# Reordering the opening of an eight-core hybrid attention and state-space layer

## What was changed

The row products on TensorE (`ada_rows`) are called apart from the sums over partitions (`ada_turn`), two of them earlier. The weight tile of load 4 is split ahead of the first tile's convolution instead of after the softplus. The second row pair of the first tile comes after the fourth sum; the second tile is projected whole after the first. The takes of tiles 0 and 2 stand ahead of the taps of tiles 3 and 5, tile 2's turn stands in the middle of tile 5's projection, and the statistics of block 1's x start one tile later. Gate rows are loaded two tiles of the load order earlier.

```diff
@@ -82,9 +82,9 @@
 
 TAKE_DT = [4] + [1] * (NB - 2) + [0]
 
-X_STATS = [{0: 0, 1: 1, 2: 2, 3: 3} if b else {3: 0, 4: 1, 5: 2, 6: 3} for b in range(NB)]
+X_STATS = [{0: (0,), 1: (1,), 2: (2,), 3: (3,)} if b else {4: (0,), 5: (1,), 6: (2, 3)} for b in range(NB)]
 X_MOMENTS = [4 if b else 6 for b in range(NB)]
-X_SCALE = [{5: (0,), 7: (1, 2, 3)} if b else {6: (0, 1), 7: (2, 3)} for b in range(NB)]
+X_SCALE = [{5: (0,), 7: (1, 2, 3)} if b else {6: (0,), 7: (1, 2, 3)} for b in range(NB)]
 
 
 def plan():
@@ -207,7 +207,7 @@
 
 
     if 2 <= n <= 5:
-        return {2: [], 3: TILES[0:1], 4: TILES[1:2], 5: TILES[2:4]}[n]
+        return {2: [], 3: TILES[0:1], 4: TILES[1:2], 5: TILES[3:4]}[n]
     keys = [due(n, 3 if TILES[n][1] == LAST and TILES[n][3] == 3 else 2)]
     return [key for key in keys if key and key[3] != 1 and not (key[1] == LAST and TILES[n][3] == 2)]
 
@@ -620,8 +620,8 @@
                         pre_load(PRE_AT[TILE[key] - 4])
                     if TILE[key] - 7 in PRE_AT:
                         pre_store(PRE_AT[TILE[key] - 7])
-                    if TILE[key] - 3 in GATE_AT:
-                        load_gate_row(GATE_AT[TILE[key] - 3])
+                    if TILE[key] - 1 in GATE_AT:
+                        load_gate_row(GATE_AT[TILE[key] - 1])
                 if key[0] == "x" and key[2:] == (0, 3) and 0 < key[1] < LAST:
 
                     sp.wait_ge(*ht_filled.at(KT * (key[1] + 1)))
@@ -675,7 +675,6 @@
 
             def ada_turn(i):
 
-                ada_rows(i)
                 pe.wait_ge(ada_sum, i + 1)
                 ada_sums(bank_o, 8 * i + 4, th[:, i % 2, :])
 
@@ -880,32 +879,39 @@
             pe.wait_ge(*xn_ready.at(NT))
             for k in range(3):
                 first_turn(k)
+            ada_rows(0)
             ada_turn(0)
             first_turn(3)
             first_turn(4)
+            ada_rows(1)
             ada_turn(1)
             project_dt(0, pair(0))
+            ada_rows(2)
             project(TILES[0], 0, 0, pair(0))
             ada_turn(2)
             first_turn(5)
             first_turn(6)
             project_dt(0, pair(1))
-            project(TILES[0], 0, 0, pair(1))
+            ada_rows(3)
             first_turn(7)
             ada_turn(3)
+            project(TILES[0], 0, 0, pair(1))
             project_dt(0, pair(2))
             project(TILES[0], 0, 0, pair(2))
-            project(TILES[1], 0, 0, range(4))
             project_dt(0, pair(3))
             project(TILES[0], 0, 0, pair(3))
-            project(TILES[1], 0, 0, range(4, KT))
+            project(TILES[1], 0, 0)
 
             for b in range(NB):
                 for p, key in enumerate(block_tiles(b)):
                     n = TILE[key]
                     g, t = key[2:]
 
-                    if n >= STAGED:
+                    if n == 5:
+                        project(key, 0, 0, range(4))
+                        turn(TILES[2])
+                        project(key, 0, 0, range(4, KT))
+                    elif n >= STAGED:
                         project(key, b, OWN0 - 4 if t == 1 else 0)
                     if b == 0 and p == TAKE_DT[b]:
                         turn_dt(b)
@@ -1104,6 +1110,8 @@
                     act.activation(h_hi[0][:, k, :], hf[:, k % 2, :], ACT.Copy).then_inc(*hhi_ready.done())
                 if i > 1:
                     split(i)
+                if i == 3:
+                    split(4)
 
             def filled(key):
                 act.wait_ge(*unit_filled.at(UNIT[key] + 1))
@@ -1265,7 +1273,7 @@
                         decay_weights(0)
                     if former and not gate_first(n):
                         conv_tanh(TILES[n - 1])
-                    if n != 2:
+                    if n not in (0, 2):
                         next_split(key)
                     if n - 1 in PRE_AT:
                         pre_high(PRE_AT[n - 1])
@@ -1774,7 +1782,9 @@
                     if b == 0 and p == TAKE_DT[b]:
                         take_dt(b)
                         take(TILES[1])
-                    if b == 0 and p == TAKE_DT[b] + 1:
+                    if n == 3:
+                        take(TILES[0])
+                    if n == 5:
                         take(TILES[2])
                     conv_taps(key)
                     if n == 0:
@@ -1782,7 +1792,7 @@
                     if former and not (n in (1, 2) or gate_first(n)):
                         conv_gate(TILES[n - 1])
                     for tile in turning(n):
-                        if not (b == 0 and (p == TAKE_DT[b] or tile == TILES[2])):
+                        if tile not in TILES[0:2]:
                             take(tile)
                     if due(n, 3) and due(n, 3)[3] == 5:
                         add_state(*due(n, 3)[1:3])
@@ -1795,8 +1805,8 @@
                         dve.tensor_tensor(gate_bc[:, cols], bank_y[:, :], bias_bc[:, cols], ALU.add
                                           ).then_inc(*gaterow_ready.done())
                     if b < LAST:
-                        if p in X_STATS[b]:
-                            x_stats(b + 1, X_STATS[b][p])
+                        for tt in X_STATS[b].get(p, ()):
+                            x_stats(b + 1, tt)
                         if p == X_MOMENTS[b]:
                             x_moments(b + 1)
                         for tt in X_SCALE[b].get(p, ()):
@@ -2046,7 +2056,7 @@
             for i in range(3):
                 h_low(0, 2 * i)
                 h_low(0, 2 * i + 1)
-            for l in (2, 3):
+            for l in (2, 3, 4):
                 split(l)
 
             def gate(s):
@@ -2078,7 +2088,8 @@
             for b in range(NB):
                 for p, key in enumerate(block_tiles(b)):
                     g, t = key[2:]
-                    next_split(key)
+                    if TILE[key]:
+                        next_split(key)
                     if TILE[key] - 1 in PRE_AT:
                         pre_low(PRE_AT[TILE[key] - 1])
```

## The computation

```python
shift, scale, gate = split(silu(c) @ w_ada + b_ada, 3)
h = standardize(x) * (1 + scale) + shift
q, k, v, g_attn, z, xbc, dt_raw, g_merge = split(h @ w_in)
xbc = silu(causal_depthwise_conv(xbc, conv_w, conv_b))     # 4 taps
...
dt = softplus(dt_raw + dt_bias)
y_ssd = ssd_chunked_scan(xs, dt, -exp(a_log), bm, cm) + xs * d_skip
y_ssd = gated_rms_norm(y_ssd * silu(z)) ; y_attn = windowed_attention(q, k, v, sinks) * silu(g_attn)
mixed = g_a * (y_attn @ w_br_attn) + g_s * (y_ssd @ w_br_ssd)
out = standardize(alpha * x + gate * (mixed @ w_out)) * ln_g + ln_b
```

## Where the time went without the edit

| | before |
|---|---|
| median time of 3 runs (lowest, highest) | 937.78 us (934.47, 941.98) |
| profiled execution, its own time | 940.41 us |
| its span on the slowest core (8 cores: 918.8 to 938.4) | 938.4 us |
| mean granted TensorE clock, cores 0-3 / 4-7 (medians) | 0.984 / 0.967 |
| PE busy | 895.2 us (95%) |
| DVE busy | 604.5 us (64%) |
| ACT busy | 384.2 us (41%) |
| POOL busy | 358.2 us (38%) |
| PE busy from 62 to 112 us | 43.27 of 50 us |
| PE busy from 112 to 200 us | 88.00 of 88 us |
| HBM traffic | 221 GB/s over the span |

### Its profile

How to read it: one execution, slowest core, us unless ns; L and a number is a source line. 1 busy time by engine, 2 the same in 40 slices (tenths; PEclk the granted TensorE clock), 3 DMA queues, 4 the chain that set the end, 5 groups by cost and what they waited for, 6 DMA issues and landing times.

```text
span 938.4 us, 13195 instructions; the slowest of 8 cores (918.8 to 938.4 us)
## 1 busy us (share of the span) xinstructions
PE 895.2 (95%) x4796; PEld 752.9 (80%) x4796; DVE 604.5 (64%) x1175; ACT 384.2 (41%) x697; POOL 358.2 (38%) x202
## 2 busy tenths in 40 slices
PE   2797999999999999999999999999999999999996
PEld 2676788787787687787777898888888889999995
DVE  5778765586775676775675733774674775655856
ACT  2463454433353543433252343433523424444561
POOL 0442354322343313243210662362461642532773
PEclk9998999998999988999999999999999999999988
DMA  8998574899996999995845456456364369587462
GB/s 256 330 312 278 203 251 158 279 320 278 299 277 189 321 283 326 306 245 187 266 159 144 129 182 219 112 173 210 112 206 156 111 203 307 165 264 230 139 203 85
DMA packets 66879, 208.13 MB, mean 222 GB/s; under 512 B 6752, under 2 KB 16256, under 8 KB 66816
## 3 DMA queue, kind: packets, MB, share of 16 engines
q1 hardware_dynamic: 58448, 203.08, 68.1%
q10 hardware_dynamic: 8368, 4.23, 1.6%
HBM read 166.35 MB, written 40.93 MB: 221 GB/s over the span
## 4 chain that ended last, share of the span: by engine, by line
PE 83%; DVE 8%; DMA 4%; ACT 2%; issue 2%; SPq 2%; DVEq 0%; ACTq 0%
PE ubank L692 20%; PE ubank L694 19%; PE ubank L693 19%; PE bank_o L763 5%; PE bank_x L749 3%; DMA ada_w<-w_ada 2%; PE ubank L793 2%; PE ubank L794 2%; PE ubank L795 2%; DVE conv L1576 1%; PE bank_y L862 1%; DMA gate_row<-w_ada 1%; PE bank_y L656 1%; DVE dtmp L1530 1%; DMA w_raw<-w_tiles 1%
## 5 line engine op out<-in xcount | busy, mean ns | idle before, releaser
L692 PE MATMUL ubank<-h_hi,w_hi 128*128 128x512 f32 (+3 forms) x944 | 353.9, 375 | 3.2 <-POOL w_lo L2026 1.7
L694 PE MATMUL ubank<-h_hi,w_lo 128*128 128x512 f32 (+3 forms) x944 | 342.9, 363 | 0.0
L693 PE MATMUL ubank<-h_lo,w_hi 128*128 128x512 f32 (+3 forms) x944 | 342.4, 363 | 0.0
L2026 POOL TENSOR_TENSOR w_lo<-w_raw,w_hi 128x1024 fp32r<-128x1024 f32 x88 | 209.8, 2394 | 281.7 <-ACT w_hi L1054 281.7
L692 PEld LDWEIGHTS ubank<-h_hi,w_hi 128*128 128x128 f32 x944 | 183.4, 194 | 32.0 <-issue 5.5
L693 PEld LDWEIGHTS ubank<-h_lo,w_hi 128*128 128x128 f32 x944 | 183.3, 194 | 27.1 <-issue 3.2
L694 PEld LDWEIGHTS ubank<-h_hi,w_lo 128*128 128x128 f32 x944 | 183.0, 194 | 26.7
L1576 DVE SCALAR_TENSOR_TENSOR conv<-ubank,prm,conv 128x509 f32<-128x509 f32 (+2 forms) x192 | 143.7, 749 | 36.1 <-ACT hist L1212 29.4
L1207 ACT ACTIVATE conv<-ubank,prm 128x512 f32<-128x512 f32 x64 | 49.7, 777 | 206.1 <-PE ubank L694 202.9
L1054 ACT ACTIVATE w_hi<-w_raw 128x1024 fp32r<-128x1024 f32 x88 | 91.9, 1054 | 19.7 <-DMA w_raw<-w_tiles 19.7
L2036 POOL TENSOR_TENSOR pre_lo<-pre_raw,pre_hi 128x1024 fp32r<-128x1024 f32 x18 | 43.1, 2395 | 109.5 <-ACT pre_hi L1063 109.5
(11 more groups left out here) (239 smaller groups left out, 1271.5 us busy)
## 6 DMA issues: line engine op xcount, KB each, us to landing
w_raw<-w_tiles SPq DMA_DIRECT2D x88, 512.0 KB, 3.7
w_hi<-w_parts SPq DMA_DIRECT2D x78, 512.0 KB, 5.4
w_lo<-w_parts SPq DMA_DIRECT2D x78, 512.0 KB, 6.5
w_parts<-w_hi SPq DMA_DIRECT2D x20, 512.0 KB, 2.9
w_parts<-w_lo SPq DMA_DIRECT2D x20, 512.0 KB, 4.1
pre_raw<-w_tiles SPq DMA_DIRECT2D x18, 512.0 KB, 7.0
w_parts<-pre_hi SPq DMA_DIRECT2D x18, 512.0 KB, 8.0
w_parts<-pre_lo SPq DMA_DIRECT2D x18, 512.0 KB, 9.0
```

The lines of the kernel that those rows point to most:

```text
L692: pe.matmul(out_ap, a_hi, m_hi, start=first, stop=False)
L693: pe.matmul(out_ap, a_hi, m_lo, start=False, stop=False)
L694: return pe.matmul(out_ap, a_lo, m_hi, start=False, stop=last)
L2026: pool.tensor_tensor(w_lo[:, l % SLOTS, 0:n], w_raw[:, l % SLOTS, 0:n], w_hi[:, l % SLOTS, 0:n].bitcast(F32), ALU.subtract).then_inc(*lo_r ...
```

## Forecast, written ahead of the run

VectorE's one order was taken to set the pace in the opening, with TensorE busy almost without a break from 112 us on. The earlier take's 3.6 us was the whole sum, for 934 us, between 929 and 939 us.

## Measured

Faster: a run takes 0.63% less time than it did.

The changed kernel takes 0.9937 of the time of the one before (95% interval 0.9916 to 0.9959): 931.59 us against 940.36 us, medians of 22 runs each. By the ratio that is 5.9 us less, with an interval of 3.9 to 7.9 us. Executions in which one half of the chip ran at a lower granted clock are left out of the ratio, and the profiled one of the kernel before was such an execution (medians of the two halves 0.984 and 0.967, after the change 0.995 and 0.994), so neither the medians, which lie 8.8 us apart, nor the two profiled executions are to be subtracted from one another. What can be compared is the opening, core by core.

What follows compares the result with a forecast made beforehand.

Steps and rivals of the forecast that it cites:

- What starts tile 6 earlier arrives at the end almost whole: TensorE is busy almost without a break from 112 us on, so an earlier tile 6 shortens the kernel almost equally.
- TensorE waits for VectorE's order, so an earlier take is an earlier tile 6: Opening: TensorE waits 4.3 us for the first take; moved ahead of taps and gate, it ends at 78.9 instead of 81.7 us.
- The third take sets tile 6 at 88.3 us, 3.6 us earlier: VectorE ends the third take at 87.9 us; TensorE turns tile 3, starting tile 6 at 88.3 us against 91.87.
- The early split removes the 1.6 us: TensorE's 1.6 us wait for a weight's low part goes, but some 1.5 us of moved matmuls keep tile 3 no earlier.
- The shift and scale sum hangs on VectorE's chain and does not move with the row products: Opening: moving the row products on TensorE leaves the time of this sum unchanged, because VectorE's chain sets it.
- The clock as the way to end slower: TensorE's clock stays low over 74 matmuls before tile 3, adding some 15 us, about 949 us; slower by over 1%: 0.06.
- The statistics come out just in time: The statistics, pushed into fewer tiles on VectorE, are ready just in time for the ninth tile.
- Earlier gate rows are worth under 1 us: Loading the gate rows earlier gains under 1 us.

Runs made afterwards that it cites:

- the low parts behind the running sums: Changed kernel plus one GpSimd wait: low parts from load 5 on start after VectorE's running sums of block 0; ratio to before 0.9921, 923.12 us.

## Afterwards

### Why the prediction was right, and where its sum was short

The kernel got faster by 5.9 us by the ratio of its times (0.9937, interval 3.9 to 7.9 us); the medians are 931.59 us and 940.36 us. The forecast was 934 us in a range of 929 to 939 us, from a gain of 3.6 us against 937.78 us. The direction and the range hold, the gain was set too low, and its 3.6 us belong to one part of the change alone. That the time came so near is in part luck: the sum lacked 1.6 us for the change and 0.7 us against it, and started from a median of three runs that lay 2.6 us below that of 22.

The main cause of what was measured is that TensorE and VectorE no longer wait for each other in the opening as they did. VectorE takes tile 0's transpose out of its bank ahead of three taps and a gate, TensorE transposes ("turns") tile 2 in the middle of tile 5's matmuls, and one pair of statistics of the next block's x (1.2 us) moved behind the third take. With these three edits alone the turn of tile 6 on TensorE comes 47.55 us after VectorE's first sum of the softplus, against 51.13 us before: 3.6 us. Before, VectorE waited 1.6 to 2.6 us for the turn of tile 2 at the third take; with the edits it waits on no core. The shares of the three were not measured apart.

The second cause is that GpSimd's low part of the fifth weight tile no longer falls on VectorE's small multiplies. Putting only that split back into the changed kernel moves the turn of tile 6 from 45.95 to 47.58 us after the softplus sum: 1.6 us. Together 5.2 us. The later statistics take 0.7 us back right behind it, so that at the turn of tile 7 the gain is 4.5 us (57.48 to 52.98 us after the softplus sum). It lies inside the interval of the kernel's time.

- **What starts tile 6 earlier arrives at the end almost whole.** Not shown. TensorE was busy 88.00 of the 88 us from 112 to 200 us in both kernels, but 0.7 us of 5.2 went at the turn of tile 7, and behind it the cores differ by more than the gain: from there to the end of the span it took 798.9 to 802.6 us before on cores 0 to 3, and 795.6 to 812.1 us after on all eight.
- **TensorE waits for VectorE's order, so an earlier take is an earlier tile 6.** Right. In the kernel with only the takes, turns and statistics moved, the first take started 16.96 us after the softplus sum; the forecast's 78.9 us for its end comes to that.
- **The third take sets tile 6 at 88.3 us, 3.6 us earlier.** Right for those edits alone, which measured 3.6 us. For the whole change it was 5.2 us after the softplus sum.
- **"The early split removes the 1.6 us", which the moved matmuls use up, so it is worth nothing.** This is the step that failed. The wait of 1.6 us did vanish and did gain nothing by itself, but the split did something else that the sum left out. Before, the low part on GpSimd ran from 62.22 to 64.57 us, across two multiplies of 32x256 on VectorE, which took 2.78 us; moved away, they took 0.60 us on all eight cores. Of the 2.2 us, 0.8 came back as a wait for ScalarE's tanh of tile 0. VectorE was treated as a fixed sequence whose operations cost what they had cost, when 2.78 us for work that a neighbouring row does in 0.47 us was the sign that the length was not its own. With the split alone moved, the turn of tile 6 came 2.2 us earlier in the median of the cores (0.8 to 3.9 us).
- **The shift and scale sum hangs on VectorE's chain and does not move with the row products.** Only in part. Before the change TensorE reached the fourth sum 0.6 to 2.0 us after VectorE's partial product on five of eight cores, so there the sum hung on TensorE; after it on three, by 1.0 us. For what follows it made no difference that shows: from that partial product to the softplus sum it took 15.92 us before (15.12 to 16.69) and 15.88 us after (15.10 to 16.98).
- **The clock as the way to end slower.** It did occur, small. Of the 20 matmuls from the fourth sum to the last dt rows 7 to 13 ran at the lower level on every core; of the 26 before, none did. On core 5 the granted clock from 46 to 54 us was 1.00 before and 0.79 after the change. In the second of these stretches the matmuls behind the fourth sum took 0.39 us (the level of 2.4 GHz), then 0.63 us (that of 1.2 GHz) from 49.11 to 51.67 us, then 0.39 us again; ahead of it stood row sums of one column, transposes and waits. On core 5 and three more it cost nothing that shows: their softplus sum came 15.04 to 15.10 us after the fourth sum, and 15.01 to 15.14 us on four cores of the kernel with the late split put back, which had the same opening and no slow matmul there. On the other four cores it came after 15.95 to 16.55 us. It did not stay down over 74 matmuls, and the 15 us did not come. (The 15 us come from the starts, 0.43 and 0.23 us apart; 74 times the difference of 0.63 and 0.40 us would be 17 us, as the matmuls overlap.)
- **The clock as a gain.** The forecast had no term for it. Before the change TensorE's clock fell to 1.2 GHz at the end of its 4.3 us wait for the first take and stood there for 6.8 us on seven cores, mostly under the matmuls of tile 5; in the changed kernel that wait is gone, and the clock fell there on no core. The one core that had only 3.4 us of it before came to the turn of tile 3 0.6 to 1.0 us earlier than the others. This is a part of the 3.6 us and not on top of it.

The windows view of core 5 before the change, then after it, 46 to 54 us (busy us and instructions of PE, PEld, DVE, ACT and POOL, granted clock, DMA share, GB/s):

```profile
46.00:54.00 8.00, 8.00 (x43) 6.39 (x43) 3.95 (x9) 3.47 (x6) 4.84 (x3) 1.00 0.96 270
```

```profile
46.00:54.00 8.00, 7.78 (x36) 5.65 (x35) 5.55 (x10) 5.12 (x8) 4.61 (x4) 0.79 0.90 247
```

The further points:

- **The statistics come out just in time.** They came 0.5 us late: the transpose of block 1's x waited that long for the scaling, and the turn of tile 7 followed that of tile 6 after 7.03 us instead of 6.34 us.
- **Earlier gate rows are worth under 1 us.** Not tried apart, and a gain of that size does not stand out from the scatter of the cores.

What stays open is the difference between 4.5 us in the opening and the 5.9 us of the ratio; no run isolates 1.4 us of 930, and the interval holds both.

What the rows show of GpSimd and VectorE has a rule behind it. The Trainium skill ("SBUF — State Buffer", section "Who interferes with whom") has the two share a pair of ports and says of it: "it's an exclusive lock". By that page the lock concerns a VectorE instruction with two SBUF inputs, beside a GpSimd instruction that reads SBUF, and copies and multiplies by a scalar when they run in a two-port mode, while one with at most one SBUF input outside these modes goes free. The rows agree on each kind: the scans (1.35 us free, 5.66 us held) and sums (0.51 and 2.65 us), which have two inputs in SBUF, and the multiplies by a column (0.60 and 2.78 us) were held, and the taps with one input in PSUM kept 2.32 us.

For the matmuls of 0.63 and 0.39 us, which start 0.43 and 0.23 us apart, the Trainium skill ("TensorE: Matmul & The Clock Gate", section "Part 1: The HAM clock gate") gives 1.2 GHz as the level of an idle or cold array and 2.4 GHz as that of a busy one. The trace agrees: the starts of matmuls of 512 columns lie nearly twice as far apart at the lower level.

### What to carry to other kernels

Before moving work off a critical chain, compare each short VectorE operation on it with the same operation elsewhere in the trace: 2.78 us for two multiplies that take 0.60 us elsewhere, or 2.65 us for three 32x1 sums that take 0.51 us, is a reason to look for a GpSimd operation that ends at the same time. If there is one, the cure is its place, not fewer VectorE instructions. Moving that operation by a few microseconds can shift the hold onto another small one, so end the GpSimd work in a gap of VectorE or beside operations that read PSUM. Where one engine's program order feeds another engine's single buffer, put the operation that frees the buffer first, and check that what moves behind it has slack.

### What the runs showed of the hardware

- A GpSimd subtraction of 128x1024, 2.35 us where VectorE did not hold it up, held a single VectorE operation for its whole length: the longest of sixteen scans on the slowest core of the kernel before took 2.552 us where the median is 0.388 us. The GpSimd subtractions grew little: 2.34 to 2.54 us before, up to 2.58 us with the late split put back and 2.89 us with the low parts behind the running sums.
- A small size does not shorten the hold: three sums over 32x1 elements, 0.51 us alone, took 2.65 us, a multiply of 32x32 grew from 0.22 to 2.36 us, and an operation of 128x16 with two inputs on the way to h (L1470 before, L1478 after) took 0.18 us where GpSimd was idle and up to 1.4 us where a subtraction of GpSimd was under way.
- Taps of 128x509 with one input in PSUM took 2.32 us for three whether GpSimd ran or not.
- Which operation is hit depends on a microsecond: with one program, that with the early split alone, the scans took 5.67 us on three cores and 3.5 us on five, and the first take came after 16.3 to 18.5 us.
- TensorE's clock fell to 1.2 GHz at the end of a wait of 4.3 us and stood there for 6.8 us on seven cores, 3.4 us on one, most of it with matmuls under way. With the takes alone moved the wait was 1.4 us, and the clock fell for 3.4 us on seven cores and not at all on one; with the wait gone it fell on none.
